# Masked logits in SBUF, and head outputs joined by a DMA and GpSimd

**Trace summary.** The page is one execution under the profiler, slowest core; times in us unless marked ns, Lnnn a source line. Parts: engine busy times, 40 slices in busy tenths (PEclk is TensorE's granted clock), DMA queues, the critical chain, the costliest instruction groups (busy, mean ns, idle before and its releaser), DMA issues.

```text
span 692.5 us, 8909 instructions
## 1 busy us (share of the span) xinstructions
PE 656.3 (95%) x3203; PEld 546.8 (79%) x3203; DVE 451.2 (65%) x750; ACT 377.8 (55%) x550; POOL 223.7 (32%) x117
## 2 busy tenths in 40 slices
PE   0899999999999999999999999999999999999996
PEld 0789987878888888888888887887878777778884
DVE  4884635667889999994059550004989898577635
ACT  6865445656661324452643545435989988874302
POOL 1001215343234243756845676340034422000000
PEclk9999999999999999999999999999999999999999
DMA  8960497353333010101110550162973440122431
GB/s 318 379 224 1 121 172 177 124 151 93 92 91 123 31 61 31 61 31 62 45 48 30 187 178 30 31 154 63 334 180 93 122 123 26 37 92 91 153 122 61
DMA packets 27910, 78.63 MB, mean 114 GB/s; under 512 B 3986, under 2 KB 8410, under 8 KB 27868
## 3 DMA queue, kind: packets, MB, share of 16 engines
q1 hardware_dynamic: 27524, 77.03, 37.2%
q10 hardware_dynamic: 344, 1.05, 0.6%
HBM read 61.25 MB, written 13.41 MB: 108 GB/s over the span
## 4 chain that ended last, share of the span: by engine, by line
PE 83%; DVE 4%; ACT 3%; SPq 3%; DMA 3%; issue 3%; POOL 1%; ACTq 0%; DVEq 0%; POOLq 0%
PE ps L795 17%; PE ps L797 17%; PE ps L796 17%; PE ps L999 4%; PE ps L1000 4%; PE ps L1001 4%; PE ps L827 3%; PE ps L859 3%; PE ps L860 2%; PE ps L879 2%; PE ps L878 2%; PE ps L947 2%; PE ps L946 2%; DMA raw<-in_w_units 2%; SPq L554 2%
## 5 line engine op out<-in xcount | busy, mean ns | idle before, releaser
L795 PE MATMUL ps<-hH,wH 128*128 128x512 f32 (+1 forms) x544 | 211.7, 389 | 1.6 <-issue 1.5
L796 PE MATMUL ps<-hL,wH 128*128 128x512 f32 (+1 forms) x544 | 210.1, 386 | 0.0
L797 PE MATMUL ps<-hH,wL 128*128 128x512 f32 (+1 forms) x544 | 210.1, 386 | 0.0
L1826 POOL TENSOR_TENSOR wL<-raw,wH 128x1024 fp32r<-128x1024 f32 x35 | 86.4, 2469 | 184.6 <-ACT wH L1053 176.2
L795 PEld LDWEIGHTS ps<-hH,wH 128*128 128x128 f32 x544 | 102.2, 188 | 21.8 <-issue 3.1
L797 PEld LDWEIGHTS ps<-hH,wL 128*128 128x128 f32 x544 | 102.1, 188 | 20.3
L796 PEld LDWEIGHTS ps<-hL,wH 128*128 128x128 f32 x544 | 102.2, 188 | 18.4
L1661 DVE CUSTOM_DVE_ANT_0 ps<-ps,bias 128x128 f32<-128x128 f32 (+3 forms) x64 | 48.7, 762 | 50.6 <-PE ps L860 50.4
L1254 ACT ACTIVATE relu<-ps,wabs 128x384 f32<-128x384 f32 (+5 forms) x48 | 40.0, 849 | 39.5 <-PE ps L879 17.2
L1668 DVE TENSOR_TENSOR phL<-ps,phH 128x512 fp32r<-128x512 f32 (+1 forms) x80 | 50.5, 635 | 13.0 <-ACT phH L1212 11.9
L1555 DVE SCALAR_TENSOR_TENSOR score<-relu,wsgn,score 128x384 f32<-128x384 f32 (+5 forms) x42 | 49.7, 1184 | 13.7 <-ACT relu L1254 10.8
(11 more groups left out here) (229 smaller groups left out, 1140.7 us busy)
## 6 DMA issues: line engine op xcount, KB each, us to landing
raw<-in_w_units SPq DMA_DIRECT2D x36, 512.0 KB, 3.4
ks<-qk_halves SPq DMA_DIRECT2D x32, 256.0 KB, 5.9
xin<-in_x SPq DMA_DIRECT2D x8, 512.0 KB, 8.1
wa<-in_w_ada SPq DMA_DIRECT2D x8, 512.0 KB, 11.9
wa<-in_w_ada SPq DMA_DIRECT2D x16, 256.0 KB, 7.5
gw<-in_w_ada SPq DMA_DIRECT2D x8, 512.0 KB, 4.2
qs<-qk_halves SPq DMA_DIRECT2D x16, 256.0 KB, 4.2
wo<-in_w_out SPq DMA_DIRECT2D x8, 512.0 KB, 9.3
```

The costliest lines, as they stand in the source:

```text
L795: pe.matmul(out, wH[slot(n)][:, kt, :], hH[:, kt, cols], start=(kt == 0), stop=False)
L796: pe.matmul(out, wH[slot(n)][:, kt, :], hL[:, kt, cols], start=False, stop=False)
L797: mm = pe.matmul(out, wL[slot(n)][:, kt, :], hH[:, kt, cols], start=False, stop=(kt == KT - 1))
L1826: g.tensor_tensor(wL[slot(n)][:], raw[slot(n)][:], wH[slot(n)][:].bitcast(F32), ALU.subtract).then_inc(s_wL, 1)
```

**Timings so far.**

| what | value |
| --- | --- |
| median of 3 runs | 696.41 us (693.77 to 696.93) |
| the profiled execution's own time | 694.33 us |
| its span in the trace | 692.5 us |
| TensorE busy in the span | 656.3 us (95%) |
| VectorE busy | 451.2 us (65%) |
| ScalarE busy | 377.8 us (55%) |
| GpSimd busy | 223.7 us (32%) |
| TensorE's share of the chain that ended last | 83% |
| granted TensorE clock | 0.998 of full speed |

**Computes.**

```python
score = jnp.where(causal[None], score, -jnp.inf)
_, sel = lax.top_k(score, topk)                      # topk = 256 of up to 1024 keys
logits = jnp.einsum('bqhd,bqkhd->bqhk', q_b, k_sel) * att_scale
logits = jnp.where(valid[:, :, None, :], logits, -jnp.inf)
p = jax.nn.softmax(logits, axis=-1)
y_attn = jnp.einsum('bqhk,bqkhd->bqhd', p, v_sel)    # all blocks
y_attn = group_rmsnorm(y_attn, gn_attn, N_HEADS) * jax.nn.silu(az)
y = jnp.concatenate([y_conv, y_attn], axis=-1) @ w_out
```

**Modification.** The masked logits of heads 1 to 7 are written to two SBUF buffers in place of PSUM, and the exponential reads them there. The outputs of the first seven heads (14 halves) are copied from PSUM with all 128 partitions by ScalarE, into `ya` or `obuf`; a DMA moves the half that stands on the wrong partitions into `tmp`, and GpSimd adds the two (`join`). The last head keeps the way of before. GpSimd also makes the high parts of four tiles of the output weights, two of these tiles are loaded later, the loads of the heads' keys are issued two heads ahead in the same order as before, and the tables of places are set anew. The new functions are in the diff.

```diff
...
-LOGITS_AT = (2, 5, 10, 13, 15, 16, 18, 20)
-MAX_AT = (1, 5, 9, 12, 14, 15, 17, 20)
-EXP_AT = (6, 9, 13, 14, 16, 18, 21, 23)
+LOGITS_AT = (2, 5, 5, 10, 16, 16, 18, 20)
+MAX_AT = (0, 6, 6, 9, 16, 16, 17, 19)
+EXP_AT = (6, 10, 15, 17, 18, 19, 22, 24)
-TMP_AT, OUT_AT = 5, 5
+TMP_AT, OUT_AT = 5, 6
+SHIFTED = 2 * (NH - 1)
-DENS_AT = {HEAD * (2 * t + 1) + (11 if t < NT - 1 else 7): t for t in range(NT)}
-KEEP_AT = {HEAD * (2 * t + 1) + (13 if t < NT - 1 else 9): t for t in range(NT)}
-SUMS_AT = {HEAD * (2 * t + 2) + 5 + 8 * half: (t, half) for t in range(NT - 1) for half in range(2)}
+DENS_AT = {HEAD * (2 * t + 1) + (13 if t < NT - 1 else 7): t for t in range(NT)}
+KEEP_AT = {HEAD * (2 * t + 1) + (14 if t < NT - 1 else 9): t for t in range(NT)}
+SUMS_AT = {HEAD * (2 * t + 2) + 7 + 8 * half: (t, half) for t in range(NT - 1) for half in range(2)}
-KEEP_SUMS_AT = {HEAD * (2 * t + 2) + 6 + 8 * half: (t, half) for t in range(NT - 1) for half in range(2)}
-OUT_HIGH_AT = {HEAD * (2 + ct) + 13: ct for ct in range(4)}
-OUT_HIGH_AT.update({LAST + x: 4 + n for n, x in enumerate((11, 14, 17, 18))})
+KEEP_SUMS_AT = {HEAD * (2 * t + 2) + 7 + 8 * half: (t, half) for t in range(NT - 1) for half in range(2)}
+OUT_HIGH_AT = {LAST + x: 4 + n for n, x in enumerate((11, 14, 17, 18))}
 OUT_LOW_AT = {LAST + x: 4 + n for n, x in enumerate((13, 18, 19))}
...
         tmp = at("tmp", [P, HALF], F32, 76)
+        obuf = at("obuf", [P, HALF], F32, 12)
+        masked = [at(f"masked{i}", [P, S], F32, kb) for i, kb in enumerate((56, 60))]
...
-        s_tmp = sem("s_tmp"); s_o = sem("s_o")
+        s_tmp = sem("s_tmp"); s_o = sem("s_o"); s_shift = sem("s_shift"); s_join = sem("s_join")
...
             if u < 4:
                 return ps[:, 4 + u, 0:n]
             return two((2, 4, 6, 2)[u - 4] if u < NB else 2 - 2 * (u % 2))[:, 0:n]
+        def out_read(engine, g):
+            if g < SHIFTED:
+                engine.wait_ge(s_tmp, g + 1)
+            else:
+                engine.wait_ge(s_o, g - SHIFTED + 1)
+        def kept_out(g):
+            h, sb = g // 2, g % 2
+            return ya[:, h // 2, HALF * sb:HALF * sb + HALF] if h % 2 == 0 else obuf[:]
+        def masked_of(u):
+            return logit_bank(u) if u < NB else masked[u % 2][:, 0:(u % NB + 1) * P]
         def wo_high(ct):
...
                     sp.dma_start(dden[HD * e:HD * e + HD, :],
                                  dd[t, NB * e:NB * e + NB, :].rearrange("(o b) n -> o (b n)", o=1).broadcast_to([HD, S])).then_inc(s_din, 16)
-            for h in range(NH):
+            def load_head(h):
                 if h == 2:
                     sp.wait_ge(s_unit, NU)
                 if h >= 2:
...
                         part = half if i == 0 else i - 1
                         sp.dma_start(dst[h % 2][HD * half:HD * half + HD, :].bitcast(F32),
                                      dqk[min(i, 1), part, h, :, :]).then_inc(s_stack[h % 2], 16)
-                if h == 2:
-                    for ct in range(KT):
+            def shift_out(g):
+                sp.wait_ge(s_tmp, g + 1)
+                if g:
+                    sp.wait_ge(s_join, g)
+                r, d = rows(g // 2), rows(g // 2 + 1)
+                sp.dma_start(tmp[r, :], kept_out(g)[d, :]).then_inc(s_shift, 16)
+            load_head(0)
+            load_head(1)
+            for h in range(NH):
+                if h + 2 < NH:
+                    load_head(h + 2)
+                if h == 0:
+                    for ct in range(KT - 2):
                         sp.dma_start(wo[:, ct, :], a["w_out"][P * ct:P * ct + P, :]).then_inc(s_wo, 16)
-                if h >= 3 and h % 2:
-                    spread_den((h - 3) // 2)
+                if h:
+                    shift_out(2 * h - 1)
+                if h < NH - 1:
+                    shift_out(2 * h)
+                    if h % 2:
+                        spread_den(h // 2)
+            sp.wait_ge(s_exp, NB * NH)
+            for ct in (KT - 2, KT - 1):
+                sp.dma_start(wo[:, ct, :], a["w_out"][P * ct:P * ct + P, :]).then_inc(s_wo, 16)
             sp.wait_ge(s_tp, last_chunk(2 * NH - 2) + 1)
             sp.dma_start(normf[:], a["norm_f"].rearrange("(o n) -> o n", o=1).broadcast_to([P, D])).then_inc(s_nf, 16)
             spread_den(NT - 1)
             sp.wait_ge(s_tp, len(CH))
-            sp.wait_ge(s_o, 2 * NH)
+            sp.wait_ge(s_o, 2)
             for b in range(2):
                 sp.dma_start(xe[:, b, :], a["x"][0, P * b:P * b + P, :]).then_inc(s_xe[b], 16)
             sp.wait_ge(s_addP, 2 * (NT - 1))
...
                 if k >= 3:
                     pe.wait_ge(s_pl, k - 2)
                 if bank == 6:
-                    pe.wait_ge(s_o, 2 * h + 1 if at_step > 5 else 2 * h - 1)
+                    out_read(pe, 2 * h if at_step > 5 else 2 * h - 2)
                 elif bank == 3:
-                    pe.wait_ge(s_exp, NB * h + (7 if h else 8))
+                    if h:
+                        pe.wait_ge(s_mx, NB * h + 7)
+                    else:
+                        pe.wait_ge(s_exp, NB)
                 elif bank == 0:
-                    pe.wait_ge(s_exp, NB * NH)
+                    pe.wait_ge(s_mx, NB * NH)
                 for j in js:
                     for b in blocks_of(sb, j):
                         o = P * b + place(js, sb, j)
...
                     pe.wait_ge(s_exp, (2, 4, 5)[u - 5])
                 elif u == NB:
                     pe.wait_ge(s_exp, NB)
+                elif u == NB + 1:
+                    pe.wait_ge(s_exp, NB)
+                    pe.wait_ge(s_evac, NU)
                 elif u > NB:
-                    pe.wait_ge(s_exp, u - 1)
-                    if u == NB + 1:
-                        pe.wait_ge(s_evac, NU)
+                    pe.wait_ge(s_mx, u - 1)
                 if h >= 2 and h % 2 == 0 and i == 5:
                     pe.wait_ge(s_dc, h // 2)
                 if h >= 3 and h % 2 == 1 and i == 5:
...
                     pe.wait_ge(s_vv, NT)
                     pe.wait_ge(s_exp, 7)
                 if js[0] == 0 and g >= 2:
-                    pe.wait_ge(s_o, g - 1)
+                    out_read(pe, g - 2)
                 if k % STEPS == 0 and turned_into(6, h, (0, 1)):
                     pe.wait_ge(s_pl, turned_into(6, h, (0, 1)))
                 for j in js:
...
                 pe.wait_ge(s_ysq, 2 * t + half + 1)
                 if t < NT - 1:
-                    pe.wait_ge(s_exp, NB * (2 * t + 2) + 8)
+                    pe.wait_ge(s_mx, NB * (2 * t + 2) + 8)
                     if half:
                         pe.wait_ge(s_sums, 2 * t + 1)
                 elif half == 0:
                     pe.wait_ge(s_dc, NT)
                 else:
-                    pe.wait_ge(s_o, 2 * NH)
+                    out_read(pe, 2 * NH - 1)
                 pe.matmul(ps[:, sums_bank(t, half), :], pairs[:], ysq[:], start=True, stop=True).then_inc(s_yss, 1)
             def out_step(b, part, half, ct):
...
                     if b >= 4:
                         pe.wait_ge(s_og, b - 3)
                     elif b == 0:
-                        pe.wait_ge(s_exp, NB * NH - 1)
+                        pe.wait_ge(s_mx, NB * NH - 1)
                     elif b == 1:
-                        pe.wait_ge(s_exp, NB * NH)
+                        pe.wait_ge(s_mx, NB * NH)
                         pe.wait_ge(s_pl, turned_into(0, NH - 1, range(2, 7)))
                         if half:
                             pe.wait_ge(s_add, 1)
                     elif b == 2:
                         pe.wait_ge(s_pl, len(CH))
                     elif half == 0:
-                        pe.wait_ge(s_o, 2 * NH - 1)
+                        out_read(pe, 2 * NH - 2)
                     else:
                         pe.wait_ge(s_add, 2)
                 if b == 0 and half == 0:
...
                     wait_wl(act, NU - 1)
                 if h:
                     act.wait_ge(s_tp, all_up_to(h - 1, sb, i) + 1)
-                A(prob_of(sb, i % 4), logit_bank(u), ACT.Exp, bias=nmx[:, u:u + 1], scale=-1.0,
+                A(prob_of(sb, i % 4), masked_of(u), ACT.Exp, bias=nmx[:, u:u + 1], scale=-1.0,
                   accum_out=den[:, h // 2, h % 2, i:i + 1]).then_inc(s_exp, 1)
             def split_prob(k):
...
                 h, sb = g // 2, g % 2
                 r, d = rows(h), rows(h + 1)
                 act.wait_ge(s_pv, last_chunk(g) + 1)
-                if g >= 1:
-                    act.wait_ge(s_o, g)
-                A(tmp[r, :], ps[d, 6 + sb, :], ACT.Copy).then_inc(s_tmp, 1)
+                if g < SHIFTED:
+                    if h % 2 and g > 2:
+                        act.wait_ge(s_join, g if sb else g - 2)
+                    A(kept_out(g), ps[:, 6 + sb, :], ACT.Copy).then_inc(s_tmp, 1)
+                else:
+                    act.wait_ge(s_join, SHIFTED)
+                    if sb:
+                        act.wait_ge(s_o, 1)
```

(48 more changed lines are left out.)

**Outcome.** The edit cost 1.8% of the run time.

The changed kernel took 707.48 us (median of 6 runs, 706.12 to 708.51) against 693.79 us for the kernel before in the same comparison; the ratio is 1.0185, 95% interval 1.0165 to 1.0206. It is 1.9% slower.

What follows compares the result with a forecast made beforehand. TensorE was taken to bound the kernel, busy 112.98 of the attention stage's 120 us. About three of 4.4 us of its waits would go and nothing elsewhere move: 696.4 - 2.9 = 693.5 us, range 689.5 to 698.5.

Steps and rivals of the forecast that it cites:

- at most 7 us could be won: Attention stage: TensorE busy 112.98 of 120 us, so at most 7.0 us to win, only where it waits for ScalarE and VectorE.
- which waits would shrink: TensorE's two largest waits in the attention stage: 2.4 us for the exponential, 2.0 us for the probabilities' low part.
- the 4.4 us of waits for the exponential and the low part: TensorE's waits in the attention stage, four of each kind; about three of the 4.4 us were expected to go.
- The 696.4 us that it started from: Time of the kernel before, from which the forecast subtracted 2.9 us.
- the exponentials' places: ScalarE's exponentials in the heads: their places in the order were taken as later by one to four.
- The moved work: VectorE loses 14 additions, 9.6 us; ScalarE four weight copies, 4.2 us; GpSimd gains some 25 us; 14 DMAs of 128 KB added.
- nothing elsewhere to move: Outside the shrinking waits no time was expected to change; the last 72 us and the projections stay as they were.
- The way to the other side: Heads: late shift and GpSimd addition delay ScalarE's copy, exponentials delay row maxima; 0.7 us in seven heads, 701.5 us; slower 0.22.

**Why the prediction was wrong.**

The forecast was a small gain, 693.5 us and at most 698.5; the kernel took 707.5 us, against 693.8 before. The main cause of the slower time is the order of one DMA queue. After each pair of heads TensorE makes a group sum from squares that GpSimd computes; the squares need the last half of the pair's outputs, which the change brings to GpSimd by a DMA of 128 KB. In the queue that DMA stood behind the six loads of 256 KB for a later head. At the first two pairs of heads it was issued 3.2 and 2.4 us after the half was there and took 7.2 and 6.5 us in place of 2.2, and TensorE, which runs in order, stood at the group sums for 7.3 and 6.1 us. A third wait of 1.8 us came from an earlier half, whose DMA was late because all of them share one destination buffer and the DMA before it had stood behind loads. Together that is 15.2 us. With the DMA of each head's last half issued ahead of the loads, and nothing else altered, the kernel took 694.5 us in place of 707.5, with 1.7 us of waits there.

- That TensorE bounds the heads (busy 113 of 120 us before), so that at most 7 us could be won, was right, and so was which waits would shrink. The forecast was about 3 us of the 4.4 us of waits for the exponential and the low part. With the masked logits in SBUF and the outputs handled as before, the kernel took 691.65 us against 694.04, a gain of 2.4 us, and these two waits fell from 4.4 to 2.0 us. That the gain is close to the forecast is in part luck: TensorE's waits for VectorE's additions of the outputs rose there from 0.4 to 2.8 us, and from 480 us on it was idle for 13.8 us as before, so how the gain came about is not shown. With the outputs on their new way and the late DMA put ahead of the loads, the two waits fell by 3.2 us, but 3.2 us of waits for GpSimd's squares and for the loads came in their place, and at 694.52 us the kernel was no faster than before.
- Two readings were off without deciding anything. The 696.4 us that it started from was the median of three runs; six runs gave 693.79. And the exponentials' places were taken as one to four later, where the tables have none to three.
- The moved work was sized well. VectorE's busy time fell by 8.2 us (forecast 9.6) and ScalarE's by 4.3 us (forecast 4.2); GpSimd's rose by 21.7 us (forecast about 25: the additions took 1.28 us and not 1.1, the copies of a weight tile 1.04 and not 2.4).
- The step that failed is "nothing elsewhere to move". GpSimd was taken for an engine with room, as its additions fill little of its time, and its way was not followed to the one place where TensorE waits for it. Before, the squares could start one VectorE addition after ScalarE's copy, and TensorE never waited for them. Afterwards a DMA, an addition of 1.28 us and the squares of 1.04 us lay between the copy and a group sum that stands at a fixed place of TensorE's order. The places of the group sums had been moved by only two, less than 2 us at about 15 us for the 20 places of a head.
- The way to the other side had been named as a DMA (shift) late in the queue, with ScalarE's next copy waiting for it and VectorE held by the SBUF buffers, at 0.7 us per head and 701.5 us. The late shift was right. The one who waits was wrong: in the changed kernel ScalarE's copies waited 1.6 us for an addition, VectorE's row maxima 3.4 us for exponentials, and TensorE 15.2 us for the squares. The size was short as well, since the 14 DMAs were given no time: for the two halves behind the long waits it was 10.4 and 8.9 us from the end of the copy to the start of the addition, where the undisturbed way took 2.3 us.
- What was left out altogether is the clock. TensorE's idle time accounts for 11.2 of the 14.1 us by which the traces differ from 480 us on. The other 2.9 us are longer busy time: after the standstill of 7.3 us the granted clock was at 0.50, that is 1.2 GHz, from 525 to 530 us, and 0.90 in the 5 us after it; behind the standstill of 6.1 us it was at 0.50 from 560 to 565 us. The Trainium skill, "TensorE: Matmul & The Clock Gate", section "What's actually happening", has the throttled clock as the default that activity releases. The trace agrees: the clock was down to 0.58 over the 5 us in which TensorE did nothing, and it came back once TensorE was at work again.

**What to carry to other kernels.**

When work moves to an idle engine over a DMA, follow the new chain to the first instruction of the in-order engine that bounds the kernel, and compare its length with the distance in that engine's order; the new engine's free time says nothing of it. Ask of each small DMA which bytes are in flight when it is issued: 128 KB landed in 2.2 us alone and in 6 to 7 us behind a head's 1.5 MB, and here it was cheaper to let the large load wait, as its data was needed a head later. A queue of its own helps against neither those bytes nor a wait that it brings into its issuing engine.

**What the runs showed of the hardware.**

- A transfer of 128 KB on ScalarE's queue was held up by a head's loads of 1.5 MB as much as one behind them in the same queue: 6.4 us against 5.9 to 7.2 us, and 2.2 us for either with none of them in flight.
- GpSimd's float32 addition took 1.28 us for 64 partitions by 512, no less than its product of two different inputs on 128 by 512 (1.28 us); its copy of 128 by 1024 took 1.04 us, against 2.41 us for the subtraction of that size.
- The exponential got hardly dearer from SBUF: on 128 by 512 it took 720 ns against 687 ns from PSUM, on 128 by 1024 1,142 against 1,110.
